# Reordering the input projections of a hybrid attention and convolution backbone: up-projections before the second gate half, latents before head roots

**Trace summary.** How to read it: one execution, slowest core, us unless ns; L and a number is a source line. 1 busy time by engine, 2 the same in 40 slices (tenths; PEclk the granted TensorE clock), 3 DMA queues, 4 the chain that set the end, 5 groups by cost and what they waited for, 6 DMA issues and landing times.

```text
span 1716.5 us, 17623 instructions
## 1 busy us (share of the span) xinstructions
PE 1525.3 (89%) x6617; PEld 777.6 (45%) x6617; DVE 609.5 (36%) x1575; ACT 345.8 (20%) x724; POOL 106.4 (6%) x181
## 2 busy tenths in 40 slices
PE   2999799999999999298997785998899994999998
PEld 1455344667644445233442232554466443444443
DVE  1149947456311114210110016697442115111122
ACT  1111232346300012011111011223253011111110
POOL 3000001310000001200000012000300000000000
PEclk9999899999999999599998896999999996999999
DMA  9312213991104074379899983333820475599995
GB/s 335 132 50 80 98 49 120 335 376 56 44 0 147 0 294 152 110 290 383 331 340 397 398 313 132 134 132 137 312 93 32 147 259 219 218 389 394 396 392 195
DMA packets 154684, 360.93 MB, mean 210 GB/s; under 512 B 6984, under 2 KB 11456, under 8 KB 154608
## 3 DMA queue, kind: packets, MB, share of 16 engines
q1 hardware_dynamic: 139648, 318.69, 50.3%
q0 software_dynamic: 11680, 30.18, 5.0%
q10 hardware_dynamic: 3280, 11.01, 1.6%
HBM read 342.45 MB, written 17.40 MB: 210 GB/s over the span
## 4 chain that ended last, share of the span: by engine, by line
PE 35%; DMA 10%; DVE 8%; SPq 3%; issue 1%; ACT 0%; POOL 0%; DVEq 0%; POOLq 0%; ACTq 0%
PE bank L757 17%; PE bank L569 12%; DMA slab<-in_moe_w_up 8%; SPq L444 3%; DVE cv L1374 3%; PE bank L547 2%; PE bank L797 1%; PE bank L792 1%; DMA slab<-in_w_mod 1%; PE bank L538 1%; PE bank L726 0%; DMA y_d<-yg 0%; DVE tmp L1419 0%; DMA yg<-y_d,rowY 0%; PE bank L849 0%
## 5 line engine op out<-in xcount | busy, mean ns | idle before, releaser
L569 PE MATMUL bank<-slab,hT 128*128 128x512 f32 (+2 forms) x1312 | 537.8, 569 | 4.7 <-ACT hT L946 3.2
L569 PEld LDWEIGHTS bank<-slab,hT 128*128 128x128 f32 x1312 | 250.9, 192 | 279.0 <-issue 270.1
L757 PE MATMUL bank<-slab,xgT 128*64 128x512 f32 x1216 | 283.3, 624 | 34.2 <-DMA slab<-in_moe_w_up 22.8
L757 PEld LDWEIGHTS bank<-slab,xgT 128*64 128x64 f32 x1216 | 101.6, 144 | 212.1 <-issue 212.1
L757 PE MATMUL bank<-slab,hhT 128*64 128x512 f32 x608 | 134.7, 595 | 1.4
L1374 DVE SCALAR_TENSOR_TENSOR cv<-ypad,convc,cv 128x512 f32<-128x512 f32 (+1 forms) x240 | 127.2, 610 | 0.0
L569 PE MATMUL bank<-headT 64*128 64x512 f32 (+3 forms) x192 | 92.3, 565 | 11.6 <-DVE headT L1511 8.4
L1536 DVE TENSOR_TENSOR tmp<-bank,sgt 128x512 f32<-128x512 f32 x24 | 16.6, 692 | 220.7 <-ACT sgt L1069 220.7
L757 PEld LDWEIGHTS bank<-slab,hhT 128*64 128x64 f32 x608 | 46.7, 137 | 76.5 <-issue 72.9
L538 PE MATMUL bank<-slab,sT 128*2 128x256 f32 x768 | 50.0, 418 | 28.7 <-DMA slab<-in_w_mod 25.3
L1714 DVE TENSOR_TENSOR hh<-bank,sg 128x512 f32<-128x512 f32 x11 | 7.6, 692 | 186.2 <-PE bank L757 186.2
(11 more groups left out here) (302 smaller groups left out, 1478.6 us busy)
## 6 DMA issues: line engine op xcount, KB each, us to landing
slab<-in_moe_w_gate SPq DMA_DIRECT2D x32, 2048.0 KB, 21.2
slab<-in_moe_w_up SPq DMA_DIRECT2D x32, 2048.0 KB, 19.8
slab<-in_moe_w_down SPq DMA_DIRECT2D x32, 2048.0 KB, 19.2
slab<-in_w_mod SPq DMA_DIRECT2D x24, 2048.0 KB, 9.3
slab<-in_w_in SPq DMA_DIRECT2D x18, 2048.0 KB, 9.1
y_d<-normg POOLq DMA_DIRECT2D x1, 8192.0 KB, 28.9
slab<-in_w_out SPq DMA_DIRECT2D x4, 2048.0 KB, 10.5
y_d<-yg ACTq DMA_DIRECT2D x11, 512.0 KB, 6.3
```

The costliest lines, as they stand in the source:

```text
L569: mm = pe.matmul(pb(key)[0:rows, c:c + n], lhs[k], rhs[k], start=k == 0, stop=k == len(lhs) - 1)
L757: mm = pe.matmul(out[v * CAP:(v + 1) * CAP, :], lhs[:, k, v * CAP:(v + 1) * CAP], cols(slab[slots[v]], k), start=k == 0, stop=k == n - 1)
```

**Starting point.**

| | us |
|---|---|
| median of 3 runs | 1718.83 (1718.3 to 1720.14) |
| profiled execution, its own time | 1718.33 |
| span of the trace | 1716.5 |
| PE busy | 1525.3 (89%) |
| DVE busy | 609.5 (36%) |
| ACT busy | 345.8 (20%) |
| DVE on the convolution's taps (L1374, 240 instructions) | 127.2 |

**Task.**

```python
def prepare(h, l, P, rope):
    cq, ckv, kpe, conv_in, gq, gk, gv, gate_logits = split_cols(h @ P['w_in'][l])
    q = (rms_norm(cq, P['mla_q_norm'][l]) @ P['mla_w_uq'][l]).reshape(b, n, MLA_HEADS, MLA_QK)
    kv = (rms_norm(ckv, P['mla_kv_norm'][l]) @ P['mla_w_ukv'][l]).reshape(b, n, MLA_HEADS, MLA_NOPE + MLA_V)
    ...                      # rms_norm per head of q, k and of gq, gk, then rotary positions

def conformer_conv(u, l, P):
    a, gt = jnp.split(u, 2, axis=-1)
    y = a * jax.nn.sigmoid(gt)
    y = depthwise_conv(y, P['conv_w'][l], P['conv_b'][l])          # 31 taps, 512 channels
    y = jax.nn.silu(layer_norm(y, P['conv_ln_g'][l], P['conv_ln_b'][l]))
    return y @ P['conv_w_o'][l]

def mix(...):
    g = jax.nn.sigmoid(gate_logits).reshape(b, n, N_BRANCH, D_MODEL)
    merged = g[..., 0, :] * o_mla + g[..., 1, :] * o_conv + g[..., 2, :] * o_gqa
    return merged @ P['w_out'][l]
```

**Change tried.** Three moves. In both layers PE does the up-projections before the second gate half, the last tile of which comes after the zT transposes; the normed convolution rows go to a tile of their own, `yln`. In both layers ACT takes the first gate half, then the root of the latents' norm, then copies cT and the first tile's up-projections, and only then takes the first heads' roots. In layer 2 the transposes that feed the taps come before b0, and the context tiles of b0 leave out the first 256 of 416 columns. The order in which weights are loaded is as it was. The PSUM plan follows the new order.

```diff
+        yln = sb("yln", o, [NT, CC])
...
-                def project(name, t, w, key=None):
+                def project(name, t, w, key=None, c0=0):
                     sl = wait_slab(pe, l, name)
-                    product(key or (l, name, t), [hT[:, k, t * P:(t + 1) * P] for k in range(KC)], [sl[:, k, 0:w] for k in range(KC)], w)
+                    product(key or (l, name, t), [hT[:, k, t * P:(t + 1) * P] for k in range(KC)], [sl[:, k, c0:w] for k in range(KC)], w - c0)
...
-                for t in range(NT):
-                    bank.wait_read(pe, (l, "h", t, 0))
-                    bank.wait_read(pe, (l, "h", t, 1))
-                    project("b0", t, W_CQKV)
-                    if t:
-                        continue
+                def conv_inputs():
 
                     for c in range(4):
                         for v in range(T):
                             bank.wait_read(pe, (l, "b1", v))
                         transposes((l, "yT", c), [(ybuf[:, v, c * P:(c + 1) * P], v * P) for v in range(T)])
+
+                if T < NT:
+                    conv_inputs()
+                for t in range(NT):
+                    bank.wait_read(pe, (l, "h", t, 0))
+                    bank.wait_read(pe, (l, "h", t, 1))
+                    project("b0", t, W_CQKV, c0=0 if t < T else QR)
+                    if t == 0 and T == NT:
+                        conv_inputs()
...
-                for t in range(T):
-                    project("g11", t, HALF, key=(l, "g", 1, 1, t))
-                for t in range(T):
-                    bank.wait_read(pe, (l, "cvb", t))
-                for c in range(4):
-                    transposes((l, "zT", c), [(ybuf[:, t, c * P:(c + 1) * P], t * P) for t in range(T)])
...
                     for hf in range(2):
                         product((l, "ukv", t, hf), [cT[:, 2, t * P:(t + 1) * P]], [ukv[:, hf * HALF:(hf + 1) * HALF]], HALF)
+
+                for t in range(T):
+                    if t == T - 1:
+                        for v in range(T):
+                            bank.wait_read(pe, (l, "cvb", v))
+                        for c in range(4):
+                            transposes((l, "zT", c), [(yln[:, v, c * P:(c + 1) * P], v * P) for v in range(T)])
+                    project("g11", t, HALF, key=(l, "g", 1, 1, t))
...
+                def first_roots():
+
+                    act.wait_ge(s["st"], 1)
+                    act.activation(stat[:, :, 0:HEAD_A], stat[:, :, 0:HEAD_A], ACT.Sqrt).then_inc(s["st"], 1)
+
+                for t in range(T):
+                    conv_gate(0, t)
                 act.wait_ge(s["csq"], 3)
                 act.activation(cstat[:], cstat[:], ACT.Sqrt).then_inc(s["csq"], 1)
-                act.wait_ge(s["st"], 1)
-                act.activation(stat[:, :, 0:HEAD_A], stat[:, :, 0:HEAD_A], ACT.Sqrt).then_inc(s["st"], 1)
...
-                conv_gate(0)
                 for c in range(3):
                     n = (T if c < 2 else NT) * P
                     key = (l, "cT", c)
                     bank.wait_full(act, key)
                     bank.read(act.activation(cT[:, c, 0:n], pb(key)[:, 0:n], ACT.Identity, scale=colg[:, c:c + 1]), key)
-                act.wait_ge(s["lnv"], 1)
-                act.activation(mv[:, 0:T, 1:2], mv[:, 0:T, 1:2], ACT.Sqrt).then_inc(s["lns"], 1)
-                conv_gate(1)
-                for c in range(4):
-                    key = (l, "zT", c)
...
                 for t in range(NT):
+                    if t == 1:
+                        first_roots()
                     if t < T:
                         q2 = q_tm[:, t].rearrange("p h d -> p (h d)")
                         copy_of((l, "uq", t, 0), q2[:, 0:HALF], pb((l, "uq", t, 0))[:])
...
+                act.wait_ge(s["lnv"], 1)
+                act.activation(mv[:, 0:T, 1:2], mv[:, 0:T, 1:2], ACT.Sqrt).then_inc(s["lns"], 1)
+                for t in range(T - 1):
+                    conv_gate(1, t)
+                for c in range(4):
+                    key = (l, "zT", c)
...
                 act.wait_ge(s["st"], 3)
                 act.activation(stat[:, :, HEAD_A:35], stat[:, :, HEAD_A:35], ACT.Sqrt).then_inc(s["st"], 1)
+                conv_gate(1, T - 1)
...
-                    bank.read(TS(ybuf[:, t, :], pb(key)[:], mv[:, t, 0:1], mv[:, t, 1:2], ALU.subtract, ALU.mult), key)
+                    bank.read(TS(yln[:, t, :], pb(key)[:], mv[:, t, 0:1], mv[:, t, 1:2], ALU.subtract, ALU.mult), key)
```

More of the change, by code:

```diff
@@ L346, in plan_layer @@
             bank.plan((l, "conv_cols"), hi)
+            for c in range(4):
+                bank.plan((l, "yT", c), hi)
             for t in range(NT):
                 bank.plan((l, "b0", t), lo)
-            for c in range(4):
-                bank.plan((l, "yT", c), hi)
             for t in range(NT):
@@ L360, in plan_layer @@
                 bank.plan((l, "cvb", t), hi)
-            for t in range(T):
-                bank.plan((l, "g", 1, 1, t), lo)
-            for c in range(4):
-                bank.plan((l, "zT", c), hi)
             for t in range(NT):
@@ L370, in plan_layer @@
                 bank.plan((l, "ukv", t, 1), lo)
+            for t in range(T):
+                bank.plan((l, "g", 1, 1, t), lo)
+            for c in range(4):
+                bank.plan((l, "zT", c), hi)
             for hf in range(2):
@@ L961, in _, with latents @@
                         h_copies("h", t)
-                copy_of((l, "b0", 0), cqkv[:, 0, :], pb((l, "b0", 0))[:, 0:W_CQKV])
+                def latents(t):
+                    c0 = 0 if t < T else QR
+                    copy_of((l, "b0", t), cqkv[:, t, c0:W_CQKV], pb((l, "b0", t))[:, 0:W_CQKV - c0])
+                if T == NT:
+                    latents(0)
                 act.wait_ge(s["pad"], 1)
@@ L966, in _ @@
                     copy_of(key, ypad[:, c, 0:T // LT, CW // 2:CW // 2 + SEQ], pb(key)[:, 0:T * P].rearrange("p (s n) -> p s n", n=SEQ))
-                for t in range(1, NT):
-                    copy_of((l, "b0", t), cqkv[:, t, :], pb((l, "b0", t))[:, 0:W_CQKV])
+                for t in range(1 if T == NT else 0, NT):
+                    latents(t)
                 act.wait_ge(s["csq"], 1)
@@ L981, in _, with conv_gate @@
                     copy_of((l, "b3", t), gq[:, t, :], pb((l, "b3", t))[:])
+                def conv_gate(hf, t):
+                    key = (l, "g", 1, hf, t)
+                    bank.wait_full(act, key)
+                    bank.read(act.activation(merged[:, t, hf * HALF:(hf + 1) * HALF], pb(key)[:], ACT.Sigmoid), key)
+                def first_roots():
+                    act.wait_ge(s["st"], 1)
+                    act.activation(stat[:, :, 0:HEAD_A], stat[:, :, 0:HEAD_A], ACT.Sqrt).then_inc(s["st"], 1)
+                for t in range(T):
+                    conv_gate(0, t)
                 act.wait_ge(s["csq"], 3)
                 act.activation(cstat[:], cstat[:], ACT.Sqrt).then_inc(s["csq"], 1)
-                act.wait_ge(s["st"], 1)
-                act.activation(stat[:, :, 0:HEAD_A], stat[:, :, 0:HEAD_A], ACT.Sqrt).then_inc(s["st"], 1)
[L987 to L992, removed]
-                conv_gate(0)
                 for c in range(3):
@@ L998, in _ @@
                     bank.read(act.activation(cT[:, c, 0:n], pb(key)[:, 0:n], ACT.Identity, scale=colg[:, c:c + 1]), key)
-                act.wait_ge(s["lnv"], 1)
-                act.activation(mv[:, 0:T, 1:2], mv[:, 0:T, 1:2], ACT.Sqrt).then_inc(s["lns"], 1)
-                conv_gate(1)
-                for c in range(4):
-                    key = (l, "zT", c)
-                    bank.wait_full(act, key)
-                    bank.read(act.activation(zT[:, c, 0:T * P], pb(key)[:, 0:T * P], ACT.Silu, scale=convc[:, c, CW + 1:CW + 2],
-                                             bias=convc[:, c, CW + 2:CW + 3]), key)
                 for t in range(NT):
+                    if t == 1:
+                        first_roots()
                     if t < T:
@@ L1017, in _ @@
                         bank.read(act.activation(v_tm[:, t, 4 * hf * VD:4 * (hf + 1) * VD].rearrange("p (h d) -> p h d", h=4), kv[:, :, NOPE:NOPE + VD], ACT.Copy), key)
+                act.wait_ge(s["lnv"], 1)
+                act.activation(mv[:, 0:T, 1:2], mv[:, 0:T, 1:2], ACT.Sqrt).then_inc(s["lns"], 1)
+                for t in range(T - 1):
+                    conv_gate(1, t)
+                for c in range(4):
+                    key = (l, "zT", c)
+                    bank.wait_full(act, key)
+                    bank.read(act.activation(zT[:, c, 0:T * P], pb(key)[:, 0:T * P], ACT.Silu, scale=convc[:, c, CW + 1:CW + 2],
+                                             bias=convc[:, c, CW + 2:CW + 3]), key)
                 act.wait_ge(s["st"], 3)
                 act.activation(stat[:, :, HEAD_A:35], stat[:, :, HEAD_A:35], ACT.Sqrt).then_inc(s["st"], 1)
+                conv_gate(1, T - 1)
                 act.wait_ge(s["nrm"], 1)
```

**Effect.**

| | before | after |
|---|---|---|
| median of 5 runs, us | 1718.83 (1714.69 to 1721.99) | 1707.69 (1704.83 to 1710.11) |
| profiled execution, its own time, us | 1718.33 | 1710.11 |
| span of the trace, us | 1716.5 | 1708.3 |

The account below looks back on a forecast made before the run. The prediction took PE to bound layer 1 and DVE layer 2 where the change acts. Gains of 6 us and some 0.7 us were to bring 1718.8 to 1712 us, range 1708 to 1717.

Parts of the forecast that it names:

- Layer 1, one wait closed and a new one opened: Layer 1, PE: the 9.75 us wait for the cT copies goes, a new idle of 4.5 us comes; 6 us won.
- the dense work as the same: Layer 1, PE behind the cvb transposes, which end near 207.3 instead of 213.4: the same dense work from there.
- Attention and experts after it start from PE and should shift whole: Stages after the projections: they start from PE, so the summed gain of 6 plus 0.7 us should carry through whole.
- Layer 2, forecast 0.7 us: Layer 2, DVE: wins back the 6.36 us up-projection wait, loses 5 us at the latents' root and about 1 at head roots.
- The price of the root behind the gate: Latents' root after the last gate tile: DVE stalls some 6 us in layer 1, PE idles 4.5; DVE loses 5 in layer 2.
- The head roots behind the first tile's copies: Layer 2, DVE: head roots taken after the first tile's copies cost about 1 us of the 6.36 us won back.
- The strongest way to a slower kernel, about 1723 us,: Latents' root holds DVE, PE's clock falls after new gaps in both layers, PE also waits for zT in layer 2; slower: 0.06.

**Why the prediction was right or wrong.**

The forecast was 1712 us, 1708 to 1717; measured was 1707.69, 0.3 us below the range. The direction and the mechanism of the projections were right, the size was too small: 6.7 us were forecast, 11.1 us came by the medians, 10 to 14 us by the interval. On TensorE (PE), layer 1's projections, from the transposes of the convolution's columns to those of the first attention heads, became 7.6 us shorter (6 were forecast), the first heads behind them, up to the third modulation product, 3.2 us (nothing was forecast), and layer 2's projections, up to the first scores, 1.1 us (0.7 were forecast).

**The main cause** is that ScalarE (ACT) copies the normed latents (cT), and so frees PSUM banks, before it waits for the first heads' square roots. In layer 1 PE had waited 9.75 us for those copies. With this one move made alone in the kernel before, layer 1's projection stage fell from 184.14 to 172.19 us; with the head roots alone put back in the changed kernel it rose from 176.53 to 184.75 us, and the kernel from 1707.69 to 1715.61. PE's new order adds little there: with the latents' root and the copies both early, the stage takes 172.19 us in the old order of PE and 170.27 in the new. The same two kernels differ more elsewhere, by 4.8 us in the first heads and by 10.2 us in layer 2, where the newer one also starts the taps earlier and has the narrow context tiles. What the order gives in the kernel before with nothing else moved, no run shows.

- **Layer 1, one wait closed and a new one opened: right in mechanism, two terms mis-sized.** The forecast took 9.75 us of PE's idle time away and added 4.5 us, for a root now taken behind the last gate tile. The trace shows 4.40 us. By the end of the transposes of the convolved rows (cvb) the forecast had 6.1 us won; 5.0 were, since 12 transposes of the latents and 16 of the rows took 2.67 and 2.48 us at half clock behind the new wait, and 1.47 and 1.93 where the latents' root was put first again.

  Behind that the forecast took the dense work as the same, without a term for PE's clock; it became 2.7 us shorter. The kernel before came out of its wait at the 1.2 GHz level: 64 instructions of the gate took 29.36 us, where they take 27.63 at full clock (measured with the head roots moved behind the copies alone). The other 0.9 us are the branch's output product, which was broken by two waits of 0.21 and 0.25 us and now runs in one piece. Half clock held for 13.7 us before, PE working in 6.1 of them, and for 3.4 us after. The Trainium skill, "TensorE: Matmul & The Clock Gate", section "What's actually happening", says that the throttled state is the default and that activity releases it; by that rule, a long wait costs more than its length, and the trace agrees: beyond its 9.75 us it cost 1.7 us in the gate and 1.35 us in 12 transposes (2.82 us, where 12 such took 1.47 just before the wait), an estimate of 3.1 us in all.
- **"Attention and experts after it start from PE and should shift whole": this step failed, and it is the larger part of the miss.** In layer 1's first heads the kernel before ran at half clock for 6.8 us and the changed one not at all, with the same instructions and the same short waits. From the first heads' transposes to the third modulation product it took 29.56 us before and 26.37 after, and 29.57 and 26.38 in a second trace of each. That is 3.2 us which came with the change in both pairs, though no edit touches the stage. What decides it is open. It isn't the wait ahead of the cvb transposes, nor PE's order alone: with the head roots behind the copies in the old order of PE there was no such wait and half clock for 10.2 us, and with the head roots put back in the new order there was half clock for 6.8 us. All four traces with both the early copies and PE's new order had none.
- **Layer 2, forecast 0.7 us: the net was about right, partly by offsetting terms.** The stage went from 117.14 to 116.01 us. The forecast's own terms, 6.36 won less 5 less about 1, make 0.4 and not 0.7. It said that VectorE (DVE) would throw away its earlier taps at the late root, and that is right: DVE waits 10.25 us there, and with the taps started late again the wait fell to 4.31 us and the stage stayed, 115.82 us.
- **The price of the root behind the gate: present in both layers, forecast at some 4.5 us of PE in layer 1 and 5 us of DVE in layer 2.** With the root put first again and all else of the change kept, the stages were 6.3 and 3.7 us shorter and the kernel took 1696.08 us, 0.9870 of before (0.9847 to 0.9893). In layer 1 the 6.3 us are the wait of 4.40 and 1.75 us of slower transposes behind it. The late root thus cost about as much as the change won. In layer 2 the gain stays below the 10.25 us of that wait because the next stop takes over: DVE then waits 8.57 us for the head roots.
- **The head roots behind the first tile's copies, forecast at about 1 us of DVE in layer 2: too small.** DVE's wait there is 2.29 us, and with the head roots put back 0.30, with the stage 1.8 us shorter.
- **The strongest way to a slower kernel, about 1723 us,** had PE's clock fall after the new waits. It did, at half for 3.4 us at 205 us, 3.4 us at 1140 us and 6.8 us at 1164 us of the trace; but in layer 1 this was less than the half clock that went away. In layer 2 DVE is the limit, but its wait of 2.29 us for the head roots ends with PE's up-projections and ACT's copies of the first tile, and the 3.4 us of half clock at 1140 us lie ahead of these.

**What to carry to other kernels.**

An engine that runs its program in order is a queue with several customers. When one takes a square root for one of them and empties banks for another, ask for each instruction who waits behind it, not only what it waits for; here one square root moved on ScalarE was worth 12 us in one layer's projections, and another, moved in the same change, took 6 back. And cost a wait of TensorE with the slow clock behind it: the work that follows pays for it, here about 3 us behind a wait of 9.75.

A change that starts one engine earlier is worth nothing while that engine waits for a third at its next stop: look for the next wait on the same engine before adding the gain to a sum. That holds for the fix as well: with the root moved first, 10.25 us of waiting became 8.57 us one stop later.

**What the runs showed of the hardware.**

The granted clock fell in a stage that no edit touches, and did so in both traces of one order of work and in neither of another: half clock for 6.8 us in the first heads of the kernel before, none in the changed one, with 3.2 us between them.

A change of ScalarE's table costs 1.28 us here and nothing after it: the gate ends at 201.25 us, the load runs from 201.27 and the root starts at 202.56. The Trainium skill, "ScalarE: Activation LUTs", section "What ACT_TABLE_LOAD costs", has about 1283 ns for the load, which agrees, and a drain of about 1380 ns beside it, which these rows do not show (0.02 us lie between the gate's end and the load); the measurement decides.

The two traces of the changed kernel have spans of 1708.3 and 1703.8 us. Of the 4.5 us between them 1.5 lie ahead of layer 1's projections and 1.9 in the last two experts, both in unchanged code, so a single trace of this kernel says little on differences below some 4 us, while its projection stages agree within 0.3 us.
